# Moving TensorE's overflow loops to the end of its program, dropping one set of filler matmuls, and loading the state layer's output weights later

**Trace summary.** The page is one execution under the profiler, slowest core; times in us unless marked ns, Lnnn a source line. Parts: engine busy times, 40 slices in busy tenths (PEclk is TensorE's granted clock), DMA queues, the critical chain, the costliest instruction groups (busy, mean ns, idle before and its releaser), DMA issues.

```text
span 728.0 us, 13207 instructions
## 1 busy us (share of the span) xinstructions
PE 633.8 (87%) x5575; PEld 404.7 (56%) x5575; DVE 192.7 (26%) x499; ACT 136.9 (19%) x301; POOL 190.2 (26%) x226
## 2 busy tenths in 40 slices
PE   8999998999999988999496989999999699596473
PEld 6888886777556646666162655446564366253130
DVE  3234233255231023102012780126302013002003
ACT  3111322232021011020014331004211012010003
POOL 1001120250699997781941000021000000000001
PEclk9999999999998999799799899999999899899898
DMA  9997967555999999999999556965798999999992
GB/s 313 352 296 158 379 172 228 217 198 215 406 421 420 423 419 415 406 425 420 423 381 344 183 160 265 422 273 203 292 423 346 424 421 422 419 421 421 420 396 75
DMA packets 86707, 244.21 MB, mean 335 GB/s; under 512 B 28052, under 2 KB 56948, under 8 KB 62580
## 3 DMA queue, kind: packets, MB, share of 16 engines
q1 hardware_dynamic: 85188, 237.50, 84.7%
q0 software_dynamic: 1056, 5.24, 1.9%
q10 hardware_dynamic: 400, 0.57, 0.3%
HBM read 239.08 MB, written 4.22 MB: 334 GB/s over the span
## 4 chain that ended last, share of the span: by engine, by line
PE 70%; DMA 20%; SPq 3%; issue 2%; DVE 2%; ACT 2%; POOL 0%; DVEq 0%; POOLq 0%
DMA ring<-in_moe_w_down 11%; PE ps L1962 11%; DMA ring<-in_moe_w_up 9%; PE ps L1698 8%; PE ps L2238 8%; PE ps L2002 7%; PE ps L1833 6%; PE ps L2022 4%; PE ps L1701 4%; PE ps L1762 4%; PE ps L1678 3%; PE ps L1829 2%; SPq L467 2%; PE ps L1895 1%; PE ps L1800 1%
## 5 line engine op out<-in xcount | busy, mean ns | idle before, releaser
L1962 PE MATMUL ps<-ring,xg 128*32 128x256 f32 x1904 | 126.3, 405 | 29.2 <-DMA ring<-in_moe_w_gate 15.1
L1962 PEld LDWEIGHTS ps<-ring,xg 128*32 128x32 f32 x1904 | 70.7, 117 | 80.1 <-issue 51.9
L2002 PE MATMUL ps<-ring,hidT 128*32 128x512 f32 x488 | 65.2, 655 | 18.1 <-DMA ring<-in_moe_w_down 14.0
L2022 PE MATMUL ps<-y_sb,pickT 128*128 128x512 f32 x128 | 59.5, 605 | 3.1 <-ACT y_sb L1012 1.6
L1698 PE MATMUL ps<-xnT,ring 128*128 128x256 f32 x256 | 57.8, 382 | 1.1 <-ACT xnT L888 0.8
L845 POOL TENSOR_TENSOR xh<-x,normw 128x1024 f32<-128x1024 f32 x1 | 2.4, 2357 | 213.3 <-DVE x L1413 213.3
L2238 PE MATMUL ps<-ring,yT 128*128 128x512 f32 x128 | 56.3, 595 | 1.6 <-ACT yT L1065 0.9
L1698 PEld LDWEIGHTS ps<-xnT,ring 128*128 128x128 f32 x256 | 47.8, 190 | 9.0 <-issue 1.0
L1418 DVE TENSOR_TENSOR hid<-sg,ps 128x256 f32<-128x256 f32 (+1 forms) x18 | 7.2, 399 | 163.4 <-ACT sg L985 152.2
L2002 PEld LDWEIGHTS ps<-ring,hidT 128*32 128x32 f32 x488 | 16.6, 119 | 51.5 <-issue 44.9
L1833 PE MATMUL ps<-pick,xn 128*128 128x256 f32 x192 | 44.0, 382 | 0.0
(11 more groups left out here) (370 smaller groups left out, 861.2 us busy)
## 6 DMA issues: line engine op xcount, KB each, us to landing
ring<-in_moe_w_up SPq DMA_DIRECT2D x59, 1024.0 KB, 17.3
ring<-in_moe_w_gate SPq DMA_DIRECT2D x59, 1024.0 KB, 12.7
ring<-in_moe_w_down SPq DMA_DIRECT2D x53, 1024.0 KB, 16.8
ring<-in_attn_w_qkv SPq DMA_DIRECT2D x11, 1024.0 KB, 11.8
ring<-in_moe_w_down SPq DMA_DIRECT2D x16, 512.0 KB, 13.2
ring<-in_ssm_w_out SPq DMA_DIRECT2D x8, 1024.0 KB, 12.4
ring<-in_attn_w_o SPq DMA_DIRECT2D x4, 1024.0 KB, 10.5
chunk_inputs<-turned POOLq DMA_DIRECT2D x3, 1024.0 KB, 10.5
```

The costliest lines, as they stand in the source:

```text
L1962: ins = mm(ps[CAP * h:CAP * (h + 1), GUB, F * half:F * (half + 1)], p.xg[:, c, CAP * (ROUND * r + h):CAP * (ROUND * r + h + 1)], w, start= ...
L2002: ins = mm(ps[CAP * h:CAP * (h + 1), DNB + b, :], hidT[:, r, j, CAP * h:CAP * (h + 1)], w, start=(j == 0), stop=(j == FT - 1), tile_positi ...
L2022: ins = mm(ps[:, u, :], p.pickT[rows, r, tt * P:(tt + 1) * P], y_sb[rows, r, 512 * b:512 * (b + 1)], start=(r == 0), stop=(r == p.rounds - 1))
```

**Starting point.**

| what | value |
|---|---|
| measured time, median of 3 | 727.4 us |
| the profiled execution's own time | 729.73 us |
| its span | 728.0 us |
| mean granted TensorE clock in it | 0.949 of full speed |
| TensorE matmul busy | 633.8 us (87%) |
| TensorE's filler L1678, all places | 23.1 us, x42 |
| data moved | 244.21 MB, 335 GB/s over the span |

**Task.**

```
def reference(x, ...):
    h = x
    for i in range(2):
        hn = rms_norm(h, norm_mix[i])
        mix = chunked_rel_attention(hn, ...) if i == 0 else s5_mixer(hn, ...)
        h = h + mix
        hn = rms_norm(h, norm_ffn[i])
        h = h + hierarchical_moe(hn, ...)       # silu(t @ w_gate) * (t @ w_up) @ w_down, 2 of 32 experts
    return rms_norm(h, norm_final)

def s5_mixer(h, ...):
    bu = u @ bbar                               # state inputs
    xs = associative_scan(affine, (abar, bu))   # 64 groups x 64 complex states
    y = gelu(Re(C xs) + d * h)
    a, g = split(y @ w_out)                     # w_out is 1024 x 2048
    return a * sigmoid(g)
```

**Modification.** TensorE's two loop bodies move behind everything else in its program: the branch's false target is now the block that follows it, and the true target lies at the end; a jump to a new last block passes over both bodies. The branch hint goes. The three fillers between the own-chunk products and the products with the carried states go, together with TensorE's wait on z_used ahead of them. SyncE's loads of w_out move: pieces 0 and 1 now wait for the state inputs (in_done 4), and pieces 2 and 3 for the last products with carried states (y_done 2), so they are issued just ahead of layer 1's first expert weights.

```diff
-WARM = {"start": 2, "choice": (5, 3), "ranks": 1, "regrouping": 2, "recurrence": 3, "last lags": 4}
+WARM = {"start": 2, "choice": (5, 3), "ranks": 1, "regrouping": 2, "last lags": 4}
...
+            sp.wait_ge(in_done, 4)
             load_wout(0)
             load_wout(1)
-            sp.wait_ge(in_done, 4)
+            sp.wait_ge(y_done, 2)
             load_wout(2)
             load_wout(3)
-            sp.wait_ge(y_done, 2)
             for s in range(RING):
                 down(1, OCT * group_of(0) + s, s, down_full[s])
...
+            branch_at = {}
+
             def layer_moe(layer):
...
                 for before_p, p, after in zip([None] + passes[:-1], passes, passes[1:] + [None]):
-                    if not after:
-                        ahead_of_branch = pe.mark_branch_hint_location()
                     moe_pe(p, before_p, after)
...
-                windows, passed_by = f"pe_windows_{layer}", f"pe_passed_by_{layer}"
-                pe.br_cmp(most, CAP, on_true=windows, on_false=passed_by, comp_op="IS_GT").branch_hint(ahead_of_branch)
-                with nc.body(windows, valid_engines=[pe.engine]):
+                branch_at[layer] = nc.cur_bb
+                pe.br_cmp(most, CAP, on_true=f"pe_windows_{layer}", on_false=f"pe_passed_by_{layer}", comp_op="IS_GT")
+                nc.switch_bb(f"pe_passed_by_{layer}")
+                pe.nop()
+
+            def windows(layer):
+
+                with nc.body(f"pe_windows_{layer}", valid_engines=[pe.engine], parent=branch_at[layer]):
                     W = more[layer]
...
-                    pe.br(passed_by)
-                nc.switch_bb(passed_by)
-                pe.nop()
+                    pe.br(f"pe_passed_by_{layer}")
...
             own_chunk(0)
-            pe.wait_ge(z_used, 1)
-            keep_warm(0, WARM["recurrence"])
             earlier_chunks(0)
...
             layer_moe(1)
+            pe.br("pe_end")
+            for layer in range(2):
+                windows(layer)
+            nc.switch_bb("pe_end")
+            pe.nop()
```

**After the run.** About level: a run takes 0.31% less time than it did.

| kernel | time, median | runs | ratio to the kernel before |
|---|---|---|---|
| before | 728.84 us | 22 | 1 |
| changed | 726.08 us | 22 | 0.9969 [0.9957, 0.9981] |

By the ratio the change is worth 2.3 us (0.0031 x 728.84), and the medians differ by 2.8 us; 7.8 us were forecast. The profiled execution of the changed kernel took 728.92 us, 2.8 us over its median, with a span of 727.2 us; the one before took 729.73 us with a span of 728.0 us. The two profiles differ by less than the two medians.

The account below looks back on a forecast made before the run. TensorE's own order was taken to bound the kernel where the change acts. Savings of 3.8, 1.7 and 2.8 us, 8.3 in sum, less 0.5 us of stall for piece 2, gave 719.6 us, range 717.0 to 725.5.

Parts of the forecast that it names:

- TensorE's order bounds this stretch, and what it saves reaches the end.: Layer 0's regrouping to the last output unit: TensorE's waits bound it, ring loads have slack, the mixer's saving arrives whole.
- Falling through at the branch saves 3.8 us, the full clock behind it 1.7 us more.: Layer 0's branch: no instruction fetch behind a jump, about 3.8 us; regrouping and four filler matmuls at full pace, 1.7 us.
- The three fillers between ready products are 2.8 us for nothing.: Mixer, fillers at 423.40 between two products that were both ready: removing them saves 2.8 us.
- Pieces 0 and 1 have time enough and are no matter.: w_out loads of pieces 0 and 1: they have over 15 us, so no cost was counted.
- Piece 2 late costs 0.5 us; it could be 4.: w_out piece 2, wanted by unit 4 about 8 us after release: 0.5 us of stall counted, possibly 4.
- The other way out, slower at 728.6 us,: Branch fetch gap stays, piece 2 lands 4 us late: 728.6 us; chance of slower by over 0.3% 0.06.

**Why the prediction was wrong.**

The kernel became 0.31% faster (728.84 to 726.08 us, ratio 0.9969, 2.3 us), where 719.6 us was forecast, a gain of 7.8 us: 8.3 us saved less 0.5 us for a late load. The main cause is a stop of TensorE for instructions, which the prediction did not have. Of the four 2 MB pieces of the mixer's output weights, pieces 0 and 1 now move while TensorE runs a dense burst of small matmuls and needs its next 16 KB of instructions, and the three filler matmuls that gave the fetch 2.8 us are gone. The packet with the instructions came 4.0 us after the burst began instead of 1.1 us, and TensorE stood still for 2.94 us, with 1.6 us more lost at a lower clock after it. With these two pieces loaded early and nothing else different, the stall was 0.41 us and the kernel took 722.7 us (ratio 0.9920). The second cause is piece 2, issued too late: with it issued earlier as well the kernel took 719.4 us (ratio 0.9872).

The old load order is no way out. With all four loads as before and the rest of the change kept, pieces 2 and 3 move over the burst, the stall was 3.21 us and the ratio 0.9963. Time is lost where loads move over the burst and no fillers stand in it.

The gain with pieces 0 and 1 early and piece 2 issued earlier, 9.3 us, give or take 2.2, is near the 8.3 us of savings that were forecast, in part by luck. In the profiles it was 8.3 us ahead where the router starts, made up of about 4.8 us at the branch, where 5.5 were forecast, 2.8 us of fillers, and 0.8 us of a stop in the burst of the kernel before, which no term of the sum had.

- **TensorE's order bounds this stretch, and what it saves reaches the end.** Right in the main. The stretch from layer 1's gather to the end took 222.2 to 222.8 us in eight profiles. Ahead of it, between router and gather, three profiles lost 0.6, 2.2 and 2.2 us at a low clock.
- **Falling through at the branch saves 3.8 us, the full clock behind it 1.7 us more.** Right in kind, the second part too large. The idle time fell from 4.58 to 0.78 us, and the own-chunk products started 4.76 us sooner, so the clock gave 1.0 us. With the layout changed alone the ratio was 0.9953 [0.9927, 0.9979], 3.4 us. Loop bodies and branch hint were changed together in every run, so their shares are not known. And the gap was read as the price of the jump, but most of it was the price of a jump under load traffic: with the jump kept and the loads moved away from it, 1.82 us of idle time were left, the mixer was 3.7 us ahead, and the kernel had a ratio of 0.9977. The gains of layout and load order at this place are thus largely one and the same. With fillers and late loads in both, the kernel with the loop bodies at the end and the one without had ratios of 0.9975 and 0.9977.
- **The three fillers between ready products are 2.8 us for nothing.** This step failed: the term was 2.8 us and gave nothing while loads moved over the burst. Taking them out then brought a stall of 2.9 to 3.2 us: counted from layer 0's last combination, the output units started at 34.6 us without and 34.5 us with them under the old load order, and 1.0 us later without them in the changed kernel. Only with no traffic did their time come back: the units then started at 31.8 and 31.4 us. The products were ready, but their instructions were not. No run takes the fillers out of the old program layout.
- **Pieces 0 and 1 have time enough and are no matter.** This step failed, and it is the costly one; the loss is the same stall as in the step before, seen from the loads. They did land in time. What counted was what their traffic held up; putting them back early gained 3.6 us, give or take 2.1 (0.9920 against 0.9969).
- **Piece 2 late costs 0.5 us; it could be 4.** The term was set too small. Its landing was put at 7 to 9 us after the event that releases the load, and it took 9.9 us, where unit 4, the first output unit that uses it, was due 7.9 us after. In the changed kernel unit 4 waited 2.03 us, and the 32 records behind it took 15.70 us against 13.9 at full pace; together the stretch from units to router grew by 4.0 us (59.83 to 63.83). It varies: with only the load order changed, in the kernel before, the wait was 0.46 us and the stretch grew by 0.7 us. Timed, issuing piece 2 earlier gave 3.5 us, give or take 2.9.
- **The other way out, slower at 728.6 us,** did not come. It counted on the jump keeping its price, and that went away.

The Trainium skill, page "Runtime: NRT & Kernel Launch", section "Instruction fetch mechanics", says that instructions come in 16 KiB blocks by a DMA queue of the sequencer's own while the current block runs, and that a taken branch out of the window forces a fetch before execution goes on. The traces agree: the changed kernel had 46 packets for 0.75 MB on its instruction queue, and at the taken branch TensorE stood for 3.85 us after the tokens were complete, or 1.08 us with the loads moved away. It also says that the fetch is hidden, as dispatch is slower than the refill. Here the measurement decides: in a burst of small matmuls TensorE stood 0.41 us for instructions without load traffic and 2.94 us with it.

What stays open: how the price of the late piece 2 splits over executions. Why the clock fell behind the stop of 2.94 us and not behind the one of 3.21 us, with all loads put back. And why the router's products and fillers ran at a low clock in some profiles, 2.2 us longer in two of them and 0.6 us in the changed kernel's, all three of kernels without the mixer's fillers, though a fourth without them, with only pieces 0 and 1 loaded early, ran at full pace there.

**What to carry to other kernels.**

"Issue" idle time in a burst of many small instructions, or behind a branch, can be a fetch of instructions: here such stops ended 2.4 to 2.9 us after a packet on the instruction queue, and in the burst one took 0.41 us without bulk loads in flight and 2.94 us with them. So before moving a load that is early enough, look at what TensorE does while it moves, and keep several megabytes away from dense bursts and taken jumps. Fillers in such a place may be buying time for a fetch; take them out together with the traffic, not alone. A load tied to the event that also releases its consumer a few microseconds later is priced at its wait and at the clock that may fall behind it (2.0 and 1.8 us here).

**What the runs showed of the hardware that was not expected.**

- In six kernels with the same program layout, the instruction packet came 1.1 us after the burst began in the two with the DMA engines idle, and 3.9 to 4.0 us after in the four with loads at some 350 GB/s. Where TensorE had stopped, it went on 2.4 to 2.9 us after the packet in either case.
- At the taken branch TensorE stood for 3.85 us after its data were ready under load traffic (4.58 us of idle time), and 1.08 us without (1.82 us); falling through, it went on at once.
- After 2.0 us of waiting in otherwise full-clock work, the granted clock of the next 16 us averaged 0.89, 1.8 us of slower matmuls; after 0.46 us none was lost. After a stop of 2.94 us for instructions the next 5.3 us averaged 0.68; after one of 3.21 us the clock stayed full.
